# Which engine makes the low halves of the gate's weights: GpSimd for all of them, or VectorE for those of the gate

## The chip, the cores and the metric

The kernel runs on one core of a Trainium2 chip. The metric is the device time of one execution in microseconds (us). The engines are TensorE (PE, its weight loads apart as PEld), VectorE (DVE), ScalarE (ACT), GpSimd (POOL) and SyncE (SP), which here only starts the loads of weights. Each engine works through its own list in order; they meet only at semaphores.

## The reference, cut to what matters

One layer of a hybrid decoder on x of 1 x 1024 x 1024, in float32:

```
z = rmsnorm(x);  u, q, k, v, g, gate_a, gate_b = split(z @ W_in)
y_A = GLU(gelu(S5(u)))            # 32 groups, one complex state of 64 per group, a scan over the sequence
y_B = rmsnorm(retention(q, k, v)) * silu(g)
h = x + (sigmoid(gate_a) * (y_A @ P_A) + sigmoid(gate_b) * (y_B @ P_B)) @ W_out
h = h + relu(rmsnorm(h) @ W_up)^2 @ W_down;  out = rmsnorm(h)
```

## The kernel before, in words

Every large product is made of three TensorE passes: each operand is held as a high part (the value rounded to the format fp32r) and a low part (value minus high part), and hi\*hi, hi\*lo and lo\*hi are summed. So each weight that arrives must be split. A load brings 128 x 1024 numbers into one of two slots of `stage`; GpSimd's `split` then rounds them into `w_hi` (a CAST, L422) and subtracts into `w_lo` (a TENSOR_TENSOR, L426). The subtraction counts up the semaphore `w_ready`. TensorE waits on `w_ready` before it uses a weight, and SyncE's load n waits until `w_ready` is n - 1, that is until the slot of two loads ago has been split.

`w_hi` and `w_lo` have two halves ("slots"). GpSimd may fill one only when TensorE has finished the products that read its old content; it waits for that on `out_ready` (`freed`).

The change lies in the stage of the gates, from 81 to 325 us. It runs in four batches b = 0 to 3. In each, TensorE computes eight gate products (gate 0 to 7), and between them the small products of the state space layer for 8 of its 32 groups. Gates 0 to 3 use one slot of weights (loads i = 0, 1 of the batch), gates 4 to 7 the other (i = 2, 3). So the weights i = 0, 1 of the next batch are split when gate 3 has ended, and i = 2, 3 when gate 7 has ended.

The state space work of a batch passes through several engines. VectorE's `prepare` builds matrices; TensorE turns them (`turn_ab`, `impulse`) and makes the inputs of the scan (`add_state`, L603); VectorE's `scan` multiplies them by phases (L1500 to L1503), runs eight TENSOR_TENSOR_SCAN (L1507), multiplies back (L1510, L1511) and writes the states `hst` (L1514, L1515); TensorE's `outputs` (L614, L620) wait for them. ScalarE sends the outputs through DRAM, and VectorE's `gelu` (L1523 to L1529) works on them, its last multiply (`y_raw`) after a sigmoid by ScalarE. Ahead of the first scan VectorE makes tables: coefficients (L1277 to L1487), and with `phases` the table `turn` (L1540 to L1556).

The `outputs` stand at a fixed place of TensorE's list: after gate 7 in batch 0, after gate 5 in batches 1 and 2, after gate 4 in batch 3. When `hst` isn't ready then, TensorE stands still, and the gates behind it do too. After batch 3 come the products of the GLU; their two loads of weights go through `split` on GpSimd, freed by gate 3 of batch 3.

VectorE's list in the stage, before: tables, `prepare(0)`, `phases`, then in a loop over b = 0 to 2 `scan(b)`, a wait for the outputs, `prepare(b + 1)`, `gelu(b)`; behind the loop `scan(3)` and the rest.

Of the kernel before, what the change touches and what calls it, by code (L numbers as in the profile page):

```python
# [12 lines left out]
F32 = mybir.dt.float32  # L13
# [3 lines left out]
ALU = mybir.AluOpType  # L17
# [30 lines left out]
LD_U, LD_GATE, LD_GLU, LD_PA, LD_RET, LD_PB, LD_OUT, LD_MLP = 0, 4, 20, 22, 26, 50, 58, 66  # L48
GR_U, GR_GATE, GR_GLU, GR_PA, GR_RET, GR_PB, GR_OUT, GR_MLP = 0, 1, 5, 6, 8, 16, 18, 20
# [51 lines left out]
def build(nc, t):  # L101
    with ExitStack() as ctx:
# [139 lines left out]
        hi_pool = sem("hi_pool")  # L242
# [168 lines left out]
        @block.gpsimd  # L411
        def _(pool):
            def split(ready, count, s, slot, u0, n_done, freed=None, quiet=None):

                if freed is not None:
                    pool.wait_ge(out_ready, freed)
                pool.wait_ge(ready, count)
                if not isinstance(n_done, int):
                    pool.sem_inc(tick_pool, 1)
                dst_hi = w_hi[:, slot, u0:u0 + 2, :].rearrange("p k c -> p (k c)")  # L420
                dst_lo = w_lo[:, slot, u0:u0 + 2, :].rearrange("p k c -> p (k c)")
                nc.gpsimd.tensor_copy(dst_hi, stage[:, s, :]).then_inc(hi_pool, 1)  # L422
                pool.wait_ge(hi_pool, n_done)
                if quiet is not None:
                    pool.wait_ge(x_scaled, quiet)
                nc.gpsimd.tensor_tensor(dst_lo, stage[:, s, :], dst_hi.bitcast(F32), ALU.subtract)\  # L426
                  .then_inc(w_ready, 1)

            def regular(n, gr, i, seen, freed, quiet=None):

                split(raw[n % 2], 16 * (seen + 1), n % 2, gr % 2, 2 * i, n + 1, freed=freed if i == 0 else None,
                      quiet=quiet)

            for i in range(4):
                regular(LD_U + i, GR_U, i, i // 2, None, quiet=4 if i == 0 else None)
            with pool.Fori(0, MT) as b:
                for i in range(4):
                    n = LD_GATE + i


                    freed = b * 8 + (OUT_GATE - 4 if i < 2 else OUT_GATE)
                    split(raw[n % 2], b * 32 + 16 * (n // 2 + 1), n % 2, (GR_GATE + i // 2) % 2, 2 * (i % 2),
                          b * 4 + (n + 1), freed=freed if i % 2 == 0 else None)
            for i in range(2):
                regular(LD_GLU + i, GR_GLU, i, (LD_GLU + i) // 2, OUT_GLU - 4)
            for j in range(2):
                for i in range(2):
                    n = LD_PA + 2 * j + i
                    regular(n, GR_PA + j, i, n // 2, OUT_GLU + 8 * j)
            with pool.Fori(0, HEADS) as h:  # L450
                for i in range(2):
                    n = LD_RET + i
                    split(raw[n % 2], h * 16 + 16 * (LD_RET // 2 + 1), n % 2, GR_RET % 2, 2 * i, h * 6 + (n + 1),
                          freed=h * 16 + (OUT_RET - 8) if i == 0 else None)
                for i in range(4):
                    n = LD_RET + 2 + i
                    split(raw_qkv[n % 2], h * 96 + 48 * (i // 2 + 1), n % 2, (GR_RET + 1) % 2, 2 * i, h * 6 + (n + 1),
                          freed=h * 16 + OUT_RET if i == 0 else None)
            g_slot = LD_RET // 2 + HEADS
            for base, gr in ((LD_PB, GR_PB), (LD_OUT, GR_OUT)):  # L460
                for j in range(2):
                    for i in range(4):
                        n = base + 4 * j + i
                        regular(n, gr + j, i, g_slot + (n - LD_PB) // 2, OUT_PB + 8 * (gr + j - GR_PB) - 8)
            with pool.Fori(0, N_FB) as f:
                for b in range(2):
                    for i in range(4):
                        n = LD_MLP + 4 * b + i
                        split(raw[n % 2], f * 64 + 16 * (g_slot + (n - LD_PB) // 2 + 1), n % 2, (GR_MLP + b) % 2,
                              2 * i, f * 8 + (n + 1), freed=f * 24 + (OUT_MLP - 8 + 8 * b) if i == 0 else None)  # L470


            pool.wait_ge(nf_in, 16)
            for p, c in enumerate((1, 3, 5)):
                pool.wait_ge(f_scaled, p + 1)
                nc.gpsimd.tensor_tensor(h_res[:, c, :], h_res[:, c, :], nf, ALU.mult).then_inc(f_done_pool, 1)
# [725 lines left out]
        def _(dve):  # L1202
# [4 lines left out]
            def lo_split(dst, src, hi):  # L1207
                V.tensor_tensor(dst, src, hi.bitcast(F32), ALU.subtract).then_inc(lo_done, 1)  # L1208

            def rstd(dst, a, width, done=None):  # L1210


                w = dst.shape[-1]
                bits, (tmp, m, y, y2) = rs_bits[:, 0:w], [rs_tmp[:, i, 0:w] for i in range(4)]
                V.tensor_scalar(m, a, -0.5 / width, -0.5 * EPS, ALU.mult, ALU.add)
                link(V.tensor_scalar(tmp, a, 1.0 / width, EPS, ALU.mult, ALU.add))
                link(V.tensor_scalar(bits, tmp.bitcast(I32), 1, None, ALU.arith_shift_right))
                link(V.tensor_scalar(y.bitcast(I32), bits, -1.0, 1597463007.0, ALU.mult, ALU.add))
                for step in range(3):
                    to = dst if step == 2 else y  # L1220
                    if w == 1:
                        link(V.tensor_scalar(y2, y, y, m, ALU.mult, ALU.mult))
                        ins = V.tensor_scalar(to, y2, 1.5, y, ALU.add, ALU.mult)
                    else:
                        link(V.tensor_tensor(y2, y, y, ALU.mult))
                        link(V.tensor_tensor(y2, y2, m, ALU.mult))
                        ins = V.scalar_tensor_tensor(out=to, in0=y2, scalar=1.5, in1=y, op0=ALU.add, op1=ALU.mult)
                    if step == 2 and done is not None:
                        ins.then_inc(done, 1)
                    else:  # L1230
                        link(ins)
# [12 lines left out]
            def lo_z(c):  # L1244
                for b in range(2):
                    n = 2 * c + b
                    dve.wait_ge(hi_done, SP_Z + n + 1)
                    lo_split(z_lo[:, 4 * b:4 * b + 4, c * P:(c + 1) * P],
                             aux[:, n % 4, :].rearrange("p (k s) -> p k s", k=4),
                             z_hi[:, 4 * b:4 * b + 4, c * P:(c + 1) * P])  # L1250
# [89 lines left out]

            lo_z(6)
            lo_z(7)

            V.tensor_tensor(ek1, ek, ek1, ALU.subtract)
            stt(th, sk, -h4[0], th, ALU.mult, ALU.add)
# [192 lines left out]
            def phases():  # L1538

                V.tensor_copy(turn[:, 0, :, 0], sr)  # L1540
                link(V.tensor_copy(turn[:, 1, :, 0], si))
                n = 1
                while n < NT:
                    if n in (8, 64):
                        unit(sr, si)
                    parts_of = 1 if n * 2 * PAIRS <= SEQ else 2
                    step_of = PAIRS // parts_of
                    for p0 in range(0, PAIRS, step_of):
                        ps = slice(p0, p0 + step_of)
                        src = turn[:, :, ps, 0:n]  # L1550
                        t1, t2 = [a[:, 0:2 * step_of * n].rearrange("p (r q n) -> p r q n", r=2, n=n) for a in (ta, tb)]
                        wr, wi = [a[:, ps].unsqueeze(1).unsqueeze(3).broadcast_to([P, 2, step_of, n]) for a in (sr, si)]
                        V.tensor_tensor(t1, src, wr, ALU.mult)
                        link(V.tensor_tensor(t2, src, wi, ALU.mult))
                        V.tensor_tensor(turn[:, 0, ps, n:2 * n], t1[:, 0], t2[:, 1], ALU.subtract)
                        link(V.tensor_tensor(turn[:, 1, ps, n:2 * n], t1[:, 1], t2[:, 0], ALU.add))  # L1556
                    squared_phase(sr, si, sr, si)
                    n *= 2
# [9 lines left out]
            tt(decay[:], decay[:], decay[:], ALU.mult)  # L1568
            tt(decay[:], decay[:], decay[:], ALU.mult)

            phases()
            with dve.Fori(0, MT - 1) as b:
                ch.enter(b, PER_BATCH)
                scan(b)
                dve.wait_ge(y_prod, b + 1)
                prepare(b + 1)
                gelu(b)
                ch.leave(MT - 1)
            scan(MT - 1)
            for m in range(MT - 1):  # L1580
# [248 lines left out]
```

## Time and profile before

| | us |
|---|---|
| median of 3 runs (1639.55 to 1641.78) | 1639.86 |
| the profiled execution's own time | 1641.72 |
| its span, from first to last instruction | 1639.9 |
| TensorE busy | 1557.7 (95% of the span) |
| VectorE busy | 741.6 (45%) |
| GpSimd busy | 474.5 (29%) |
| mean granted clock of TensorE | 0.981 of full speed |

The profiled execution is one of the slower ones: its time is 1.86 us above the median of the three runs. TensorE is nearly always busy, so what a change is worth is what it takes from or adds to the few gaps of TensorE. Rows of the trace name the line of the kernel, the engine, the operation, the tile written and the tiles read, partitions x elements, and in brackets how long the engine stood idle before and what it waited for.

### The profile page before, as it was taken

The page shows a single profiled execution, that of the slowest core. Times are in us where ns is not written, and L with a number is a line of the kernel's source. Part 1 is how long each engine was busy: PE and PEld are TensorE (multiplying, and loading weights), DVE is VectorE, ACT ScalarE, POOL GpSimd, SP SyncE. Part 2 cuts the span into 40 slices and gives each one's busy share as a digit, 9 for nine tenths or more (in the row PEclk, how much of TensorE's full clock was granted, in tenths as well). Part 3 has the DMA queues.
Part 4 walks back from the last instruction along what each step waited for, and adds up shares of the span by engine and source line. Part 5 has one row for each costly group of instructions (what it writes and reads, how often), then busy time and mean ns, then how long its engine had stood idle before and what let it go on. Part 6 is the DMA issues. An engine that isn't in the chain of part 4 may idle for free.

```text
span 1639.9 us, 20796 instructions
## 1 busy us (share of the span) xinstructions
PE 1557.7 (95%) x7608; PEld 1304.7 (80%) x7608; DVE 741.6 (45%) x1610; ACT 285.1 (17%) x583; POOL 474.5 (29%) x267
## 2 busy tenths in 40 slices
PE   5996999999999999889999999999999999999996
PEld 4785788789888888777888888888888888888884
DVE  6797655551554546366624722323222222222225
ACT  4110111210222222132102410202010101001013
POOL 1331142333131313312333305142333324150601
PEclk9997999999999999999999999999999999999998
DMA  5342343354110101102441102011111102020202
GB/s 170 109 122 75 88 124 108 110 190 144 40 52 26 51 26 49 53 8 88 168 180 52 50 2 77 26 54 49 51 51 47 55 26 77 13 90 0 90 0 102
DMA packets 94210, 118.64 MB, mean 72 GB/s; under 512 B 24528, under 2 KB 58448, under 8 KB 94160
## 3 DMA queue, kind: packets, MB, share of 16 engines
q1 hardware_dynamic: 62416, 78.49, 14.8%
q10 hardware_dynamic: 31744, 39.48, 7.6%
q8 instruction: 32, 0.52, 0.1%
q14 instruction: 18, 0.15, 0.0%
HBM read 96.05 MB, written 20.97 MB: 71 GB/s over the span
## 4 chain that ended last, share of the span: by engine, by line
PE 84%; DVE 9%; SPq 2%; ACT 1%; issue 1%; ACTq 1%; DMA 1%; POOL 0%; DVEq 0%
PE acc L483 26%; PE acc L484 26%; PE acc L485 26%; SPq L343 1%; DVE tb L1507 1%; PE aux L721 1%; PE aux L727 1%; DVE rsn L1623 1%; DMA stage<-in_w_in 1%; PE aux L730 1%; PE aux L614 1%; DVE kvk L1626 1%; PE aux L620 1%; ACTq L951 1%; DVE y_raw L1529 0%
## 5 line engine op out<-in xcount | busy, mean ns | idle before, releaser
L422 POOL CAST w_hi<-stage 128x1024 fp32r<-128x1024 f32 x130 | 146.2, 1125 | 1068.9 <-PE acc L485 1028.4
L426 POOL TENSOR_TENSOR w_lo<-stage,w_hi 128x1024 fp32r<-128x1024 f32 x130 | 323.6, 2489 | 16.5 <-DVE x_in L1241 6.1
L483 PE MATMUL acc<-m_hi,w_hi 128*128 128x512 f32 x512 | 199.3, 389 | 0.0
L485 PE MATMUL acc<-m_hi,w_lo 128*128 128x512 f32 x512 | 199.2, 389 | 0.0
L484 PE MATMUL acc<-m_lo,w_hi 128*128 128x512 f32 x512 | 199.2, 389 | 0.0
L483 PE MATMUL acc<-w_hi,hid_hi 128*128 128x512 f32 x512 | 199.2, 389 | 0.0
L484 PE MATMUL acc<-w_lo,hid_hi 128*128 128x512 f32 x512 | 199.2, 389 | 0.0
L485 PE MATMUL acc<-w_hi,hid_lo 128*128 128x512 f32 x512 | 199.2, 389 | 0.0
L483 PE MATMUL acc<-z_hi,w_hi 128*128 128x512 f32 x448 | 179.4, 400 | 15.5 <-DVE z_lo L1208 10.8
L483 PE MATMUL acc<-w_hi,z_hi 128*128 128x256 f32 (+1 forms) x512 | 192.0, 375 | 0.0
L1764 DVE TENSOR_TENSOR h_res<-h_res,acc 128x512 f32<-128x512 f32 x128 | 87.9, 687 | 228.9 <-PE acc L485 228.9
L485 PE MATMUL acc<-z_hi,w_lo 128*128 128x512 f32 x448 | 176.2, 393 | 0.0
L484 PE MATMUL acc<-z_lo,w_hi 128*128 128x512 f32 x448 | 176.1, 393 | 0.0
L485 PE MATMUL acc<-w_hi,z_lo 128*128 128x256 f32 (+1 forms) x512 | 175.5, 343 | 0.0
L484 PE MATMUL acc<-w_lo,z_hi 128*128 128x256 f32 (+1 forms) x512 | 175.5, 343 | 0.0
L1208 DVE TENSOR_TENSOR hid_lo<-relu,hid_hi 128x512 fp32r<-128x512 f32 x64 | 44.9, 701 | 222.2 <-ACT hid_hi L863 222.2
L1173 ACT ACTIVATE relu<-acc 128x512 f32<-128x512 f32 x64 | 38.4, 600 | 565.7 <-PE acc L485 565.5
L483 PEld LDWEIGHTS acc<-z_hi,w_hi 128*128 128x128 f32 x448 | 85.4, 191 | 36.1 <-DVE z_lo L1208 11.9
L485 PEld LDWEIGHTS acc<-w_hi,hid_lo 128*128 128x128 f32 x512 | 96.1, 188 | 20.0
L483 PEld LDWEIGHTS acc<-w_hi,hid_hi 128*128 128x128 f32 x512 | 96.1, 188 | 19.9
L485 PEld LDWEIGHTS acc<-m_hi,w_lo 128*128 128x128 f32 x512 | 96.1, 188 | 19.9
L483 PEld LDWEIGHTS acc<-m_hi,w_hi 128*128 128x128 f32 x512 | 96.1, 188 | 19.9
(251 smaller groups left out, 2260.8 us busy)
## 6 DMA issues: line engine op xcount, KB each, us to landing
stage<-in_w_up SPq DMA_DIRECT2D x32, 512.0 KB, 3.6
stage<-in_w_down SPq DMA_DIRECT2D x32, 512.0 KB, 3.2
stage<-in_w_in SPq DMA_DIRECT2D x28, 512.0 KB, 3.7
gate_dram<-gate_t ACTq DMA_DIRECT2D x32, 256.0 KB, 2.0
x_in<-in_x SPq DMA_DIRECT2D x8, 512.0 KB, 8.9
stage<-in_w_in SPq DMA_DIRECT2D x32, 128.0 KB, 2.4
stage<-in_w_in SPq DMA_DIRECT2D x16, 256.0 KB, 3.0
gb_t<-gate_dram ACTq DMA_DIRECT2D x16, 256.0 KB, 2.7
```

Source lines behind the costliest of these rows:

```text
L343: sp.dma_start(coef[rows, i, :], t[name][0, gp::2, :].rearrange("g p -> p g"), allow_slow_non_contiguous=True).then_inc(lam_in, 16)
L422: nc.gpsimd.tensor_copy(dst_hi, stage[:, s, :]).then_inc(hi_pool, 1)
L426: nc.gpsimd.tensor_tensor(dst_lo, stage[:, s, :], dst_hi.bitcast(F32), ALU.subtract)\
L483: nc.tensor.matmul(out, s_hi, m_hi_, start=first, stop=False)
L484: nc.tensor.matmul(out, s_hi, m_lo_, start=False, stop=False)
L485: return nc.tensor.matmul(out, s_lo, m_hi_, start=False, stop=last)
L614: nc.tensor.matmul(aux[:, 2 + gp, q * P:(q + 1) * P], toep[:, gp * QP + q, :], u_blk[:, 2 * q + gp, :], start=(q == 0), stop=False)
L620: mm = nc.tensor.matmul(aux[:, 2 + gp, q * P:(q + 1) * P], mat[rows, q, 1:T + 1, :].rearrange("p t c -> p (t c)"), hst[rows, ri, q, 0:NT], ...
L721: nc.tensor.matmul(aux[:, 3, 0:DV], kvk[:, c % 2, :], vv[:, c % 2, :], start=True, stop=True)
L1173: nc.scalar.activation(relu[:, n % 2, :], acc[:, n % 4, :], ACT.Relu).then_inc(out_free, 1)
L1208: V.tensor_tensor(dst, src, hi.bitcast(F32), ALU.subtract).then_inc(lo_done, 1)
L1764: V.tensor_tensor(h_res[:, c, hs], h_res[:, c, hs], acc[:, n % 4, :], ALU.add)\
```

## The change

In the loop over the gate's loads GpSimd runs `cast` in place of `split`: it rounds, and doesn't subtract, nor does it wait for its own cast. VectorE makes the 16 differences, 128 x 1024 each, in `weight_lo`, which waits for the cast (`hi_pool`) and counts up `w_ready` in GpSimd's place. For batch 0 they stand at two places among the tables, and for batch b + 1 two behind `scan(b)` and two behind `gelu(b)`. GpSimd waits for the last of them before it goes on to the weights of the GLU.

```
+            def cast(ready, count, s, slot, u0, freed=None):
+                if freed is not None:
+                    pool.wait_ge(out_ready, freed)
+                pool.wait_ge(ready, count)
+                pool.sem_inc(tick_pool, 1)
+                dst_hi = w_hi[:, slot, u0:u0 + 2, :].rearrange("p k c -> p (k c)")
+                nc.gpsimd.tensor_copy(dst_hi, stage[:, s, :]).then_inc(hi_pool, 1)
...
-                    split(raw[n % 2], b * 32 + 16 * (n // 2 + 1), n % 2, (GR_GATE + i // 2) % 2, 2 * (i % 2),
-                          b * 4 + (n + 1), freed=freed if i % 2 == 0 else None)
+                    cast(raw[n % 2], b * 32 + 16 * (n // 2 + 1), n % 2, (GR_GATE + i // 2) % 2, 2 * (i % 2),
+                         freed=freed if i % 2 == 0 else None)
+            pool.wait_ge(w_ready, LD_GLU)
...
+            def weight_lo(n, slot, u0, done):
+                dve.wait_ge(hi_pool, done)
+                V.tensor_tensor(w_lo[:, slot, u0:u0 + 2, :].rearrange("p k c -> p (k c)"), stage[:, n % 2, :],
+                                w_hi[:, slot, u0:u0 + 2, :].rearrange("p k c -> p (k c)").bitcast(F32), ALU.subtract)\
+                 .then_inc(w_ready, 1)
...
             lo_z(6)
             lo_z(7)
+
+            def gate_lo(b, i):
+                n = LD_GATE + i
+                weight_lo(n, (GR_GATE + i // 2) % 2, 2 * (i % 2), b * 4 + (n + 1))
+
+            gate_lo(0, 0)
+            gate_lo(0, 1)
...
+            gate_lo(0, 2)
+            gate_lo(0, 3)
             phases()
             with dve.Fori(0, MT - 1) as b:
                 ch.enter(b, PER_BATCH)
                 scan(b)
+                gate_lo(b + 1, 0)
+                gate_lo(b + 1, 1)
                 dve.wait_ge(y_prod, b + 1)
                 prepare(b + 1)
                 gelu(b)
+                gate_lo(b + 1, 2)
+                gate_lo(b + 1, 3)
                 ch.leave(MT - 1)
             scan(MT - 1)
```

The first place is GpSimd's list, the body of the loop over the batches and the first weight of the GLU behind it. Before, each cast of the body is followed by its subtraction:

```order
L422 CAST w_hi<-stage 128x1024 [waits raw0]
L423 REGISTER_ALU
L426 TENSOR_TENSOR w_lo<-stage,w_hi 128x1024 [waits hi_pool]
L422 CAST w_hi<-stage 128x1024 [waits raw1]
L423 REGISTER_ALU
L426 TENSOR_TENSOR w_lo<-stage,w_hi 128x1024 [waits hi_pool]
L436 REGISTER_ALU
L436 COMPARE_AND_BRANCH
L422 CAST w_hi<-stage 128x1024 [waits raw0,out_ready]
L426 TENSOR_TENSOR w_lo<-stage,w_hi 128x1024 [waits hi_pool]
```

The same place of GpSimd's list with the change:

```order
L436 CAST w_hi<-stage 128x1024 [waits raw0]
L436 CAST w_hi<-stage 128x1024 [waits raw1]
L445 REGISTER_ALU
L445 COMPARE_AND_BRANCH
L422 CAST w_hi<-stage 128x1024 [waits raw0,out_ready,w_ready]
L426 TENSOR_TENSOR w_lo<-stage,w_hi 128x1024 [waits hi_pool]
```

The subtractions have left the loop; the GLU's split keeps its subtraction and has a wait on `w_ready` more.

The second place is VectorE's list between the tables of the coefficients and `phases`, before:

```order
L1282 TENSOR_TENSOR spin<-spin,coef 128x16 [waits chain_v] x2
L1282 TENSOR_TENSOR decay<-coef 128x16 [waits chain_v]
L1282 TENSOR_TENSOR decay<-decay 128x16 [waits chain_v] x2
L1540 COPY turn<-spin 128x16 [waits chain_v]
L1541 COPY turn<-spin 128x16
```

and with the change:

```order
L1299 TENSOR_TENSOR decay<-coef 128x16 [waits chain_v]
L1299 TENSOR_TENSOR decay<-decay 128x16 [waits chain_v] x2
L1223 TENSOR_TENSOR w_lo<-stage,w_hi 128x1024 [waits hi_pool,chain_v]
L1223 TENSOR_TENSOR w_lo<-stage,w_hi 128x1024 [waits hi_pool]
L1564 COPY turn<-spin 128x16
L1565 COPY turn<-spin 128x16
```

Two differences of batch 0 now stand ahead of `phases`.

The third place is VectorE's list at the end of the loop, where `gelu(b)` ends and the scan of the next batch begins (that of batch 3 in the rows), before:

```order
L1529 TENSOR_TENSOR y_raw<-y_ch,tb 128x8x128 [waits gelu_sig]
L1572 REGISTER_ALU [waits y_done]
L1572 COMPARE_AND_BRANCH
L1498 MEMSET hst 128x8
L1500 TENSOR_TENSOR ta<-aux,turn 128x1024 [waits x_state,chain_v]
```

and with the change:

```order
L1553 TENSOR_TENSOR y_raw<-y_ch,tb 128x8x128 [waits gelu_sig]
L1222 REGISTER_ALU [waits y_done]
L1223 TENSOR_TENSOR w_lo<-stage,w_hi 128x1024 [waits hi_pool]
L1222 REGISTER_ALU
L1223 TENSOR_TENSOR w_lo<-stage,w_hi 128x1024 [waits hi_pool]
L1598 REGISTER_ALU
L1598 COMPARE_AND_BRANCH
L1522 MEMSET hst 128x8
L1524 TENSOR_TENSOR ta<-aux,turn 128x1024 [waits x_state,chain_v]
```

Two differences now stand between a gelu and the next scan.

## Rows read from the trace of the kernel before

**Rows 1.** Who waited for whom, whole span: total us, times, longest.

```profile
PE aux L614 <- DVE hst L1515: 19.6, 3, 14.9
```

**Rows 2.** Chain that ended last, TensorE's outputs (batches 0, 1, 3): start, us.

```profile
145.29 3.79 PE aux L614 x16
...
192.26 2.05 PE aux L614 x16
194.30 1.99 PE aux L620 x32
...
295.02 1.79 PE aux L614 x16
```

**Rows 3.** Timeline of VectorE, tables of batch 0, and two rows undisturbed: start, us.

```profile
54.95 0.17 DVE L1344 TENSOR_TENSOR coef<-coef 128x16 f32<-128x16 f32 x1
...
83.67 0.91 DVE L1439 MEMSET toep<- 128x1024 f32 x1 [9.43 <-ACT cti L908]
84.61 1.53 DVE L1466 TENSOR_TENSOR car<-ctr,pwr 128x576 f32<-128x576 f32 x1
...
107.91 2.62 DVE L1554 TENSOR_TENSOR tb<-turn,spin 128x256 f32<-128x256 f32 x1
...
115.89 0.42 DVE L1555 TENSOR_TENSOR turn<-ta,tb 128x256 f32<-128x256 f32 x1
...
131.80 2.32 DVE L1458 TENSOR_TENSOR spin<-coef 128x16 f32<-128x16 f32 x1
...
152.18 0.76 DVE L1466 TENSOR_TENSOR car<-ctr,pwr 128x576 f32 x1 [6.95 <-PE aux L620]
```

**Rows 4.** Timeline of GpSimd, at four places of the stage: start, us.

```profile
59.28 1.04 POOL L422 CAST w_hi<-stage 128x1024 fp32r<-128x1024 f32 x1 [11.92 <-PE acc L485]
...
106.67 1.04 POOL L422 CAST w_hi<-stage 128x1024 fp32r<-128x1024 f32 x1 [18.27 <-PE acc L485]
...
184.03 2.39 POOL L426 TENSOR_TENSOR w_lo<-stage,w_hi 128x1024 fp32r<-128x1024 f32 x1
...
289.65 1.04 POOL L422 CAST w_hi<-stage 128x1024 fp32r<-128x1024 f32 x1 [17.30 <-PE acc L485]
```

**Rows 5.** Timeline of VectorE: the same subtraction for y, three in a row.

```profile
304.84 3.50 DVE L1208 TENSOR_TENSOR y_hl<-y_raw,y_hl 128x1024 fp32r<-128x1024 f32 x3 [11.75 <-ACT y_hl L863]
```

**Rows 6.** Timeline of VectorE, batch 1: last gelu multiply, eight scans, one of them alone.

```profile
173.89 2.22 DVE L1529 TENSOR_TENSOR y_raw<-y_ch,tb 128x1024 f32 x1 [6.47 <-ACT tb L970]
...
180.93 7.35 DVE L1507 TENSOR_TENSOR_SCAN tb<-decay,ta 128x128 f32<-128x128 f32 x8
...
184.15 2.55 DVE L1507 TENSOR_TENSOR_SCAN tb<-decay,ta 128x128 f32<-128x128 f32 x1
```

**Rows 7.** Timeline of ScalarE: gate 3 of batch 1; seven transfers, batches 2 and 3.

```profile
179.09 0.60 ACT L925 ACTIVATE gate_t<-acc 128x512 f32<-128x512 f32 x1 [4.75 <-PE acc L485]
...
223.08 4.58 ACTq L951 DMA_DIRECT2D toep<-toep  x7
...
272.91 5.35 ACTq L951 DMA_DIRECT2D toep<-toep  x7
```

**Rows 8.** Page, DMA issues: count, KB each, median us to landing.

```profile
stage<-in_w_in SPq DMA_DIRECT2D x28, 512.0 KB, 3.7
```

**Rows 9.** Timeline of VectorE, `scan(3)`: its first and some later instructions.

```profile
281.80 0.07 DVE L1498 MEMSET hst<- 128x8 f32 x1 [0.25 <-DVE y_raw L1529]
...
285.75 2.63 DVE L1507 TENSOR_TENSOR_SCAN tb<-decay,ta 128x128 f32<-128x128 f32 x8
...
289.68 2.10 DVE L1511 TENSOR_TENSOR aux<-tb,turn 128x1024 f32<-128x1024 f32 x1
...
292.41 0.68 DVE L1515 TENSOR_TENSOR hst<-ta,aux 128x512 f32<-128x512 f32 x1
```

**Rows 10.** Busy us by stretch: PE, PEld, DVE, ACT, POOL, then granted PEclk, DMA share, GB/s.

```profile
39.00:44.00 5.00, 0.42 (x3) 0.04 (x1) 4.67 (x13) 0.00 (x0) 3.49 (x3) 0.76 0.90 210
...
145.30:152.00 6.70, 6.70 (x49) 6.35 (x50) 0.00 (x0) 0.05 (x1) 0.00 (x0) 0.59 0.00 0
```

## The prediction

> **What bounds the kernel now.** TensorE is busy for 95% of the span, so I first read who waits for whom and keep only the waits of TensorE. One matters in the stage that the change touches: the `outputs` (L614) wait for VectorE's `hst` three times, 19.6 us in all, 14.9 of them once [rows 1]. The chain that ended last says where: the outputs of batch 0 start at 145.29, those of batch 1 at 192.26, those of batch 3 at 295.02 [rows 2]. The long wait is that of batch 0; batches 1 and 2 share the other 4.7 us; batch 3 has none. So TensorE waits for VectorE's tables and scans, and the next view is VectorE's timeline. There the reader is to see instructions that take far longer than their like: a product of 128x576 took 1.53 us at 84.61 and 0.76 at 152.18; one of 128x256 took 2.62 at 107.91 where 115.89 shows 0.42; one of 128x16 took 2.32 at 131.80 where 54.95 shows 0.17 [rows 3]. GpSimd's timeline gives the cause: at each such place it is splitting weights. A TENSOR_TENSOR_SCAN that started at 184.15 took 2.55 us, and GpSimd's subtraction that started at 184.03 took 2.39 [rows 4, 6]: the scan waited it out. The eight scans of batch 1 took 7.35 us, those of batch 3, with GpSimd idle, 2.63 [rows 6, 9].
>
> **Batch 0: the chain from the tables to the outputs.** VectorE starts it at 83.67, when ScalarE's copy frees the space [rows 3], and works without a pause until the outputs. Eight of its rows ahead of the scan are stretched in this way, the first at 84.61, the last at 131.80 [rows 3]; with their undisturbed likes subtracted they lose 0.77 + 2.21 + 0.77 + 2.20 + 0.73 + 2.08 + 0.85 + 2.15 = 11.8 us. The change takes the subtractions out. What is left of GpSimd here are casts of 1.04 us [rows 4]. The two for gates 4 to 7 of batch 0 end at about 83, ahead of the chain. The two freed by gate 3 of batch 0 come at 106.67 as now [rows 4] and can hold VectorE for 1.04 each: 2.0 us lost. The last two, which come at 130.6 now, need a load that waits for the first difference behind `scan(0)`, so they come after that scan. VectorE pays for two differences ahead of `phases`. The trace has the same subtraction on VectorE, of y: three took 3.50 us, 1.17 each [rows 5]; two are 2.3. So `hst` is earlier by 11.8 - 2.0 - 2.3 = **7.5 us**, and since all of the 14.9 us is waiting for it, TensorE gains it whole. Bounds: 4.7 if the two casts cost what two subtractions of 2.39 do [rows 4], 9.5 if they meet no instruction that they hold up.
>
> The first two differences of batch 0 cost nothing. They hold VectorE from 54.95, where the next table row stands, until the cast that starts at 59.28 has ended and two differences and a second cast have passed, to about 64: 9 us. That stretch ended in 9.43 us of idle time [rows 3, 4], and the tables there lose less to GpSimd than now. Without that cover it would be up to 9 us on the chain just costed.
>
> **Batches 1 and 2.** Both are alike. The scan gets two differences in front, 2.3 us, and loses the collision with GpSimd's two splits: 7.35 - 2.63 = 4.7 us [rows 6, 9]. The casts that replace them now wait for loads that start only when the differences release `stage`; a load lands in 3.7 us [rows 8], so they fall on the scan's first instructions, which read PSUM and aren't stretched now. `hst` is earlier by 2.4 us, the wait was half of 4.7, so it goes: **2.3 us** each, 4.6 together. Bounds: 0.4 each if both casts arrive late and hit the scans (2 x 1.04, less than 0.1 of slack), 2.3 at most, for then TensorE has no wait left to lose. Does TensorE wait for the differences instead? Gate 4 needs them: `y_raw` ends at 176.1, two differences later it is 178.5, and gate 3 ends at 179.09 [rows 6, 7]. No, by 0.6 us, and the first half of the weights is ready 1.2 us sooner. Loads of the next weights, queued behind them on SyncE, have a whole half batch.
>
> **Batch 3.** Here nothing was to be gained and the two differences are in the way. The GLU's split stays on GpSimd with its subtraction; it starts at 289.65, when gate 3 ends [rows 4]. The scans of batch 3 ran from 285.75 to 288.38, just ahead of it; only one later instruction was caught (289.68, 2.10 us) [rows 9]. With 2.4 us in front, the eight scans begin at 288.15 and five have run when the split comes. From then on I let the engines take turns, one whole instruction each, as the rows at 184 show. GpSimd has a cast, a subtraction, a cast, a subtraction: 2 x (1.04 + 2.39) = 6.9 us [rows 4]. Three scans of 0.33 fit between. So VectorE has its scans behind it and is free at 289.8 + 6.9 + 1.0 = 297.7; L1510 and L1511 follow, 1.3 each by the 288.38 to 289.68 that the first took, and the writes of `hst`, 1.3 (291.78 to 293.09): 301.5. TensorE is ready at 295.02 [rows 2, 9]. **It waits 6.4 us.** Bounds: 0 if the split came after the scan, 7.5 if VectorE is a further microsecond late.
>
> TensorE's clock must be told apart. Between 39 and 44 us TensorE had 0.42 us of work, a gap under 5 us, and the mean granted clock there was 0.76: it had fallen to the lower level (1.2 GHz of 2.4) inside the gap. After the gap of 14.9 us the stretch of the outputs was granted 0.59 and took 6.6 us (49 matmuls in a stretch of 6.70), against 2.05 + 1.99 = 4.0 in batch 1 [rows 2, 10]. So a gap of 6.4 us may cost from 0 to **2.6 us** behind it. The nearest row is the shorter gap, and that did drop, so I take 2.6. In batch 0 the gap shrinks to 7.4 us, which is longer still, so its cold start stays.
>
> The Trainium skill has a rule that speaks against more two-input work on VectorE beside GpSimd (SBUF — State Buffer, "Who interferes with whom"): an instruction with two SBUF inputs and a GpSimd instruction that reads SBUF lock each other out for a whole instruction, in order of issue, and aren't merely slowed. The scan at 184.15, 2.55 us beside a subtraction of 2.39, agrees [rows 4, 6]. By the rule batch 3 waits the 6.4 us above; if the two only halved each other's speed, the 5.1 us of VectorE's work still open at 289.65 would take at most twice that until GpSimd is done, to 299.7, a wait of 4.7.
>
> **Sum.** 7.5 + 4.6 - 6.4 - 2.6 = 3.1 us saved. The profiled execution took 1641.72, 1.86 above the median of the runs, and its span of 1639.9 is the median almost exactly; I subtract from the median: 1639.86 - 3.1 = 1636.8. What a measurement can tell from no change is 0.2%, 3.3 us, so the forecast sits just inside.
>
> **Rivals.**
> A, the forecast, 1636.8: the gains come, and batch 3 gives most back.
> B, batch 3 hardly collides. ScalarE's seven transfers ahead of the last gelu took 5.35 us in batch 3 and 4.58 in batch 2, one of them being long [rows 7]. If that hiccup of 0.8 is chance and doesn't return, the scans begin at 287.4 and one is left when the split comes. Taking turns again, VectorE is done at 289.75 + 1.04 + 0.33 + 2.39 + 1.3 + 1.04 + 1.3 + 1.3 = 298.4, the wait is 3.4 us, and after so short a gap I let the clock stay up. 7.5 + 4.6 - 3.4 = 8.7: 1631.2. Against it: the other batches have no such long transfer, so it may belong to the place in the program.
> C, late casts: loads take longer than 3.7 us, the casts of batches 1 and 2 hit the scans, and those waits shrink by 0.4 each only. 7.5 + 0.8 - 9.0 = -0.7: 1640.6, no change. For it: 3.7 is a median [rows 8]. Against: little else loads then.
> D, slower: a difference of weights costs VectorE what it costs GpSimd, 2.39 us in place of 1.17. Two more of 1.2 stand in each chain: batch 0 gains 5.1, batches 1 and 2 gain nothing, batch 3 waits about 8 (its scans start 2.4 us later still, and GpSimd's turns end at the same time) + 2.6. Net 5.5 lost: 1645.4. It decides from about 1.6 us a difference, where gain and loss balance. Against it: the same operation on y took 1.17 [rows 5]. That the change doesn't do what it says isn't open: the rows of the lists show the subtractions moved.
>
> **How the numbers follow.** A 0.46, B 0.28, C 0.14, D 0.12. A has about half of its weight beyond 3.3 us (the clock may stay up, or the casts at 106.67 cost less). So faster: 0.23 + 0.28 = 0.51; same: 0.23 + 0.12 = 0.35 with most of C; slower: D and the rest of C, 0.14. The range leaves out D and the far edges of B and C: 1629.8 to 1641.0. A by itself holds 1634 to 1639.
>
> **What would show it.** VectorE's tables should lose their 2 us rows, the first outputs start near 137.8, and `hst` no longer hold up TensorE in batches 1 and 2. The outputs of batch 3 should follow a gap of about 6 us, with scans of over 1 us beside GpSimd's split of the GLU's weights, and a granted clock of about half behind it. A difference should show 1.1 to 1.3 us. I am wrong if that gap is missing (B), if gate 4 of a batch waits for a difference, or if the casts lie in the scans.

## The result and the profile after

| | before | after |
|---|---|---|
| median of 5 runs each, us | 1639.55 (1637.80 to 1641.78) | 1630.16 (1624.96 to 1633.55) |
| the profiled execution's own time | 1641.72 | 1633.55 |
| its span | 1639.9 | 1631.8 |
| VectorE busy | 741.6 | 736.3 |
| GpSimd busy | 474.5 | 433.9 |

The ratio after to before is 0.9936, 95% interval 0.9911 to 0.9962: faster by 0.4 to 0.9%. The profiled execution of after is the slowest of its five runs, 3.4 us above their median, so the two profiles differ by 8.2 us and the medians by 9.4.

First the waits, for the whole span, and then for the stretch of batch 3 (us in all, times, longest); they answer to [rows 1]:

```profile
PE aux L624 <- DVE hst L1539: 10.2, 3, 7.0
...
PE aux L624 <- DVE hst L1539: 2.8, 1, 2.8
```

19.6 us of waiting for `hst` are now 10.2: 7.0 in batch 0 (14.9 before), 0.4 in batch 1, none in batch 2 (2.3 each before) and 2.8 in batch 3 (none before). No wait of TensorE for a difference of the gate's weights is listed. The chain that ended last has the outputs of batches 0 to 3, as [rows 2] has them of before:

```profile
136.71 3.78 PE aux L624 x16
140.49 3.04 PE aux L630 x32
181.93 2.05 PE aux L624 x16
...
234.92 2.05 PE aux L624 x16
...
285.17 3.07 PE aux L624 x16
288.24 2.55 PE aux L630 x32
```

The outputs of batch 0 come 8.6 us earlier, those of batch 1 10.3, those of batch 3 9.9 (295.02 to 285.17). Part of it goes again directly: batch 3's outputs take 3.07 + 2.55 = 5.6 us where they took 1.79 + 1.99 = 3.8 before, the 1.79 in [rows 2] and the 1.99 in the row behind it:

```profile
296.81 1.99 PE aux L620 x32
```

VectorE's timeline after shows the work of the change:

```profile
83.00 0.91 DVE L1463 MEMSET toep<- 128x1024 f32 x1 [6.73 <-ACT cti L918]
83.95 0.76 DVE L1490 TENSOR_TENSOR car<-ctr,pwr 128x576 f32<-128x576 f32 x1
...
97.25 2.36 DVE L1223 TENSOR_TENSOR w_lo<-stage,w_hi 128x1024 fp32r<-128x1024 f32 x2
...
106.20 1.01 DVE L1579 TENSOR_TENSOR turn<-ta,tb 128x128 f32<-128x128 f32 x1
107.13 1.12 DVE L1580 TENSOR_TENSOR turn<-ta,tb 128x128 f32<-128x128 f32 x1
...
174.52 3.43 DVE L1531 TENSOR_TENSOR_SCAN tb<-decay,ta 128x128 f32<-128x128 f32 x8
...
266.51 2.21 DVE L1553 TENSOR_TENSOR y_raw<-y_ch,tb 128x1024 f32 x1 [10.83 <-ACT tb L980]
268.84 2.36 DVE L1223 TENSOR_TENSOR w_lo<-stage,w_hi 128x1024 fp32r<-128x1024 f32 x2
...
275.11 3.43 DVE L1531 TENSOR_TENSOR_SCAN tb<-decay,ta 128x128 f32<-128x128 f32 x8
...
277.34 1.20 DVE L1531 TENSOR_TENSOR_SCAN tb<-decay,ta 128x128 f32<-128x128 f32 x1
...
278.57 3.24 DVE L1534 TENSOR_TENSOR ta<-tb,turn 128x1024 f32<-128x1024 f32 x1
281.85 1.95 DVE L1535 TENSOR_TENSOR aux<-tb,turn 128x1024 f32<-128x1024 f32 x1
...
296.85 3.50 DVE L1218 TENSOR_TENSOR y_hl<-y_raw,y_hl 128x1024 fp32r<-128x1024 f32 x3 [11.74 <-ACT y_hl L873]
```

Two differences take 2.36 us. The product of 128x576 that took 1.53 in [rows 3] takes 0.76, and the rows of over 2 us are gone from the tables; two short ones of about 1 us are left, beside the casts at 106.00. In batch 3 one scan is stretched, the eighth, with 1.20 us, and then the two multiplies behind the scans, 3.24 and 1.95 us; the second took 2.10 in [rows 9] as well, the first 1.23 before. The last row answers to [rows 5]: 304.84 has become 296.85, 8.0 us earlier at the end of the stage. GpSimd's timeline shows what stood beside them:

```profile
106.00 2.11 POOL L436 CAST w_hi<-stage 128x1024 fp32r<-128x1024 f32 x2 [23.60 <-PE acc L495]
...
173.10 1.04 POOL L436 CAST w_hi<-stage 128x1024 fp32r<-128x1024 f32 x1 [27.73 <-DMA stage<-in_w_in]
176.62 1.05 POOL L436 CAST w_hi<-stage 128x1024 fp32r<-128x1024 f32 x1 [2.48 <-DMA stage<-in_w_in]
...
277.11 1.16 POOL L422 CAST w_hi<-stage 128x1024 fp32r<-128x1024 f32 x1 [23.23 <-PE acc L495]
278.34 2.39 POOL L426 TENSOR_TENSOR w_lo<-stage,w_hi 128x1024 fp32r<-128x1024 f32 x1
280.67 2.04 POOL L422 CAST w_hi<-stage 128x1024 fp32r<-128x1024 f32 x1
282.79 3.21 POOL L426 TENSOR_TENSOR w_lo<-stage,w_hi 128x1024 fp32r<-128x1024 f32 x1
```

The GLU's split starts 2.0 us after the scans of batch 3 (277.11 against 275.11), where the prediction had 1.5. Its last two instructions are themselves longer than their 1.04 and 2.39. The second cast of batch 1, at 176.62, falls into the scans that began at 174.52. ScalarE's seven transfers ahead of the last gelu took 5.07 us (5.35 in [rows 7]):

```profile
260.31 5.07 ACTq L961 DMA_DIRECT2D toep<-toep  x7
```

Windows in the columns of [rows 10], one for the outputs of batch 0, one for batch 3's gap, one behind it:

```profile
136.70:143.60 6.90, 6.89 (x49) 6.55 (x50) 2.36 (x2) 0.04 (x1) 1.04 (x1) 0.57 0.50 151
282.40:285.20 2.80, 0.04 (x2) 0.03 (x1) 2.68 (x3) 0.60 (x1) 2.72 (x2) 1.00 0.63 241
285.20:291.00 5.80, 5.80 (x49) 5.46 (x50) 0.00 (x0) 0.16 (x1) 0.80 (x1) 0.71 0.28 93
```

Batch 0 still starts at a low granted clock (0.57; 0.59 before), and so does batch 3 (0.71), after a gap of only 2.8 us.

### The profile page after: what moved, and what is told of

It reads as the page before. It is cut to its first block, busy times and chain, and to the rows that moved or that the text cites. A ratio compares the mean times of both kernels' runs of the same rounds, so it can differ in the third digit from the quotient of the medians.

```text
span 1631.8 us, 20790 instructions
## 1 busy us (share of the span) xinstructions
PE 1559.8 (96%) x7608; PEld 1306.3 (80%) x7608; DVE 736.3 (45%) x1626; ACT 284.6 (17%) x583; POOL 433.9 (27%) x251
## 4 chain that ended last, share of the span: by engine, by line
PE 85%; DVE 9%; SPq 2%; ACT 1%; ACTq 1%; issue 1%; DMA 1%; POOL 0%; DVEq 0%
PE acc L493 26%; PE acc L495 26%; PE acc L494 26%; SPq L343 1%; PE aux L731 1%; PE aux L737 1%; DVE rsn L1653 1%; PE aux L624 1%; DMA stage<-in_w_in 1%; PE aux L740 1%; PE aux L630 1%; DVE kvk L1656 1%; ACTq L961 1%; DVE tb L1531 1%; SPq L340 0%
## 5 line engine op out<-in xcount | busy, mean ns | idle before, releaser
L422 POOL CAST w_hi<-stage 128x1024 fp32r<-128x1024 f32 x114 | 128.1, 1124 | 915.9 <-PE acc L495 873.6
L426 POOL TENSOR_TENSOR w_lo<-stage,w_hi 128x1024 fp32r<-128x1024 f32 x114 | 280.6, 2462 | 15.2 <-DVE x_in L1258 6.1
L494 PEld LDWEIGHTS acc<-w_lo,hid_hi 128*128 128x128 f32 x512 | 96.1, 188 | 20.0
```

Source lines behind the costliest of these rows:

```text
L494: nc.tensor.matmul(out, s_hi, m_lo_, start=False, stop=False)
```

## The experiments

Each edit is against the kernel after. The extra products of e2, e3, e6, e9 and e10 only rewrite scratch tiles that the scan fills anew; no run leaves work out.

**e1: GpSimd splits the GLU's weights only when the last scan is over.**

```
             pool.wait_ge(w_ready, LD_GLU)
+            pool.wait_ge(scanned, MT)
```

> The changed kernel, but GpSimd waits for the states of the last scan before it splits the GLU's weights, which are needed only three gates later. Theory (the two differences cost time in batch 3 only because they push the scans under GpSimd's split): VectorE's scan has 10.4 us undisturbed from its first instruction, so the states are ready 0.8 us before TensorE is, the gap of 2.8 us ahead of the outputs of batch 3 goes, and with it the low clock behind it; 1625 to 1628 us, ratio to the kernel before about 0.9915. Rival (the differences cost time by their own length, or the gap is not what the split makes): the gap stays above 2 us, time as with the change, ratio about 0.9936.

Median 1624.06 us; ratio to before 0.9899 (0.9885 to 0.9914). The scans of batch 3 in VectorE's timeline, and its outputs in the chain:

```profile
273.36 2.63 DVE L1532 TENSOR_TENSOR_SCAN tb<-decay,ta 128x128 f32<-128x128 f32 x8
```

```profile
281.16 1.79 PE aux L625 x16
```

The scans take their 2.63 us, the outputs have no gap ahead of them and run at full clock (granted 1.00), and TensorE waits for no weight of the GLU behind them. The states stand ready 1.3 us before the outputs; 0.5 of that is a shorter stretch of ScalarE's transfers (4.56 us, 5.07 in after), so the gap would be gone without it too. The collision was the whole loss in batch 3. Its gap and its clock are 2.8 + 1.8 = 4.6 us in the traces; the ratio fell from 0.9936 (and 0.9946 in e5, below) to 0.9899, that is by 6 to 8 us. The rest isn't shown to be the wait's: batch 0's outputs, for one, took 5.5 us for after's 6.8 behind the same gap of 7.0, and in e5, with no edit, 5.7.

**e2: two products more in front of the last scan. e3: the same with e1's wait.**

```
                 ch.leave(MT - 1)
+            for _ in range(2):
+                tt(ta[:], ta[:], tb[:], ALU.mult)
             scan(MT - 1)
```

> The changed kernel with two more VectorE instructions of 128x1024 (scratch only, about 1.25 us each) in front of the last scan, so that all eight scans meet GpSimd's split of the GLU's weights. Theory (the engines take turns, one whole instruction each): GpSimd's four instructions of 6.9 us pass with one scan between each two; the states are ready 8.2 us after gate 4 instead of 2.8, and the clock falls in the gap more often; 1635 to 1638 us, ratio about 0.998. Rival (the delay is only handed on): the gap grows by 2.5 us, to 5.3; about 1633 us, ratio 0.996.

> Both edits: two more VectorE instructions in front of the last scan, and the GLU's split held back until its states are written. Theory (the collision costs, not the length): the states are ready 10.4 us after the scan's first instruction, 1.7 us after gate 4, so a gap of 1.7 us in place of 8.2; 1627 to 1630 us, ratio about 0.993. Rival (length alone): as in the run without the held-back split, a gap of 5 us or more, ratio 0.996 to 0.998.

e2: 1636.68 us, ratio 0.9978 (0.9968 to 0.9988); e3: 1626.62 us, 0.9914 (0.9901 to 0.9926). The first of batch 3's outputs in TensorE's timeline of e2, with the gap in brackets:

```profile
289.21 3.68 PE L624 MATMUL aux<-u_blk,toep 128*128 128x128 f32 x16 [7.19 <-DVE hst L1539]
```

The same in e3:

```profile
284.07 2.05 PE L625 MATMUL aux<-u_blk,toep 128*128 128x128 f32 x16 [1.76 <-DVE hst L1540]
```

Both kernels hold the same work; only the turns are missing in e3. The gap falls from 7.2 to 1.8, the clock behind it stays up, and the median is 10.1 us lower; gap and clock of batch 3 are 7.0 of it. The added 2.5 us by themselves cost 2.6 by the medians and a gap of 1.8 in the trace (e3 against e1). It isn't the length of VectorE's chain that costs most, but where it lies beside GpSimd.

**e9 and e10: one product more, of 128x1024 and of 128x640; e6: one of 128x256.** They ask whether the delay passes on as it is or the gap jumps.

```
                 ch.leave(MT - 1)
+            tt(ta[:], ta[:], tb[:], ALU.mult)
             scan(MT - 1)
```

> The changed kernel with one short VectorE instruction (128x256 of scratch, 0.45 us) in front of the last scan, so that the scans stand to GpSimd's split as the prediction had them. Theory (turns of whole instructions): two or three scans are left when the split begins, each waits for one of GpSimd's instructions, and the gap in batch 3 jumps from 2.8 to between 5 and 6.5 us; 1633 to 1637 us, ratio about 0.9965. Rival (the delay is handed on as it is): gap 3.3 us, time within 0.5 us of the changed kernel's.

> VectorE gets one product of 128x1024 (about 1.3 us, scratch tile only, nothing left out) ahead of the last scan, where the kernel after has none and e2 had two. Turn-taking theory: the scans begin 0.5 to 1.0 us before GpSimd's split of the GLU weights instead of 1.9 to 2.0, five or fewer scans are done when it comes, the other scans and L1534 and L1535 each wait out one GpSimd instruction, the scan group grows from 3.43 to 5 us or more, and the gap before the outputs of batch 3 is 6 to 7.2 us, 2 to 3 times the 1.3 that were added. Rival, that VectorE's delay passes on as it is: gap 2.8 + 1.3 = 4.1. Time: 3 to 5 us above the kernel after.

> One product of 128x640 (about 0.85 us) ahead of the last scan. Turn-taking theory: scans begin about 1.1 us before the split, four to six of them done; the remaining ones take turns; gap 4.5 to 7 us. Rival, delay passed on as it is: gap 3.6. If ScalarE's seven transfers take 4.57 instead of 5.1 in the profiled execution, everything stands 0.5 us earlier and the gap is 3 to 5.

e6: 1631.56 us, ratio 0.995 (0.9932 to 0.9967), gap 2.7; its transfers took 4.57 us, which made up for the added product, so its scans stood as in after and it decided nothing. e9: 1634.47, 0.9958 (0.9941 to 0.9975), gap 6.4. e10: 1632.5, 0.9944 (0.9928 to 0.9961), gap 6.3. VectorE's timeline in e9, first the eight scans as a group, then four of them alone:

```profile
276.59 8.51 DVE L1531 TENSOR_TENSOR_SCAN tb<-decay,ta 128x128 f32<-128x128 f32 x8
...
277.56 1.19 DVE L1531 TENSOR_TENSOR_SCAN tb<-decay,ta 128x128 f32<-128x128 f32 x1
...
278.68 2.56 DVE L1531 TENSOR_TENSOR_SCAN tb<-decay,ta 128x128 f32<-128x128 f32 x1
...
281.16 1.19 DVE L1531 TENSOR_TENSOR_SCAN tb<-decay,ta 128x128 f32<-128x128 f32 x1
...
282.27 2.51 DVE L1531 TENSOR_TENSOR_SCAN tb<-decay,ta 128x128 f32<-128x128 f32 x1
```

GpSimd's split in e9:

```profile
277.26 1.22 POOL L422 CAST w_hi<-stage 128x1024 fp32r<-128x1024 f32 x1 [23.24 <-PE acc L495]
278.56 2.40 POOL L426 TENSOR_TENSOR w_lo<-stage,w_hi 128x1024 fp32r<-128x1024 f32 x1
280.90 1.17 POOL L422 CAST w_hi<-stage 128x1024 fp32r<-128x1024 f32 x1
282.15 2.35 POOL L426 TENSOR_TENSOR w_lo<-stage,w_hi 128x1024 fp32r<-128x1024 f32 x1
```

One scan waits out one GpSimd instruction, pair by pair: 1.19 beside 1.22, 2.56 beside 2.40, 1.19 beside 1.17, 2.51 beside 2.35. And the gap jumps: scans 2.0 us ahead of the split give 2.8, scans 0.8 ahead (e10; 276.54 against 277.34) give 6.3, scans 0.67 ahead 6.4. Beyond the jump it grows slowly: e2's scans began 0.73 behind the split (277.44 against 276.71), and its gap is 7.2, not the 8.2 expected, for the first cast fell on L1526 and L1527, which kept their 0.69 and 0.68. The rival's 3.6 and 4.1 are refuted. No run has its scans between 2.0 and 0.8 ahead.

**e4: half of the change.** VectorE makes the differences of gates 4 to 7 only; GpSimd splits those of gates 0 to 3 whole.

```
+                    if i == 0:
+                        pool.wait_ge(w_ready, b * 4 + LD_GATE)
+                    if i < 2:
+                        split(raw[n % 2], b * 32 + 16 * (n // 2 + 1), n % 2, (GR_GATE + i // 2) % 2, 2 * (i % 2),
+                              b * 4 + (n + 1), freed=freed if i % 2 == 0 else None)
+                    else:
+                        cast(raw[n % 2], b * 32 + 16 * (n // 2 + 1), n % 2, (GR_GATE + i // 2) % 2, 2 * (i % 2),
+                             freed=freed if i % 2 == 0 else None)
...
-            gate_lo(0, 0)
-            gate_lo(0, 1)
...
-                gate_lo(b + 1, 0)
-                gate_lo(b + 1, 1)
```

> Half of the change: VectorE makes the differences of gates 4 to 7 only, GpSimd splits the weights of gates 0 to 3 whole, as before. Theory (the gain comes from the subtractions that GpSimd no longer makes beside the tables and scans; those freed by gate 3 are the larger part): batch 0 wins about 3 us, the scans of batches 1 and 2 meet both the two differences in front and GpSimd's splits, so each gap grows from 2.3 to about 4.7, batch 3 loses as with the change; 1643 to 1648 us, ratio about 1.003. Rival (every moved subtraction is worth the same): half of the gain, about 1635 us, ratio 0.997.

Median 1647.47 us; ratio 1.0043 (1.0028 to 1.0057): this half alone is slower than before. Its waits for `hst`, and two rows of VectorE's timeline, a small one of the tables and the scans of batch 2:

```profile
PE aux L630 <- DVE hst L1543: 21.4, 4, 11.3
```

```profile
112.04 2.36 DVE L1485 TENSOR_TENSOR spin<-coef 128x16 f32<-128x16 f32 x1
...
238.61 7.49 DVE L1535 TENSOR_TENSOR_SCAN tb<-decay,ta 128x128 f32<-128x128 f32 x8
```

The subtractions of gates 0 to 3 still fall on the tables at 107 to 114 and on the scans (7.49 us for eight, as in [rows 6]), and the two differences in front of each scan come on top: gaps of 11.3, 4.5, 4.1 and 1.5. That is 1.8 us more than before, and the three longer ones each have a low clock behind them: 190 to 250 us was granted 0.95. The wait that the edit adds on GpSimd isn't what holds its splits: in batches 1 and 2 they start at 177.22 and 237.13, when their loads land.

**e5: the kernel after once more**, beside e6 to e8.

> The changed kernel itself once more, beside the others on one chip. Theory (the size of the gap ahead of the outputs of batch 3 hangs on some tenths of a microsecond, and the clock falls in it or not): 1626 to 1633 us, ratio 0.991 to 0.996, a gap between 2 and 7 us in batch 3. Rival (the first result was off): outside of that.

Median 1629.75 us, ratio 0.9946 (0.9927 to 0.9965); its profile has the gap of 7.0 and that of 2.8 again, with transfers of 5.09. So 2.8, not 6.4, in both profiles of this kernel.

**e7: e1, and the second pair of batch 0's differences moved into VectorE's idle time ahead of its wait for ScalarE's copy. e8: e7, and GpSimd's casts for gates 0 to 3 of batch b, from 1 on, wait until scan b - 1 is over.** e7:

```
             pool.wait_ge(w_ready, LD_GLU)
+            pool.wait_ge(scanned, MT)
...
+            gate_lo(0, 2)
+            gate_lo(0, 3)
             dve.wait_ge(ct_ready, 1)
...
-            gate_lo(0, 2)
-            gate_lo(0, 3)
             phases()
```

e8 has in addition, in the body of GpSimd's loop (batch 0 written out ahead of it):

```
+                    if i == 0 and not isinstance(b, int):
+                        pool.wait_ge(scanned, b)
```

> The changed kernel with GpSimd's split of the GLU's weights held back until the last scan is done, and the two differences of batch 0 that stood ahead of the phase tables moved ahead of VectorE's wait for ScalarE's copy, where it stood idle for 6.7 us. Theory (what VectorE does between that copy and the outputs of batch 0 is paid by TensorE one for one): the differences overhang the idle time by about 0.9 us in place of 2.36 on the chain, the gap ahead of the first outputs shrinks from 7.0 to 5.5 us; 1622 to 1625 us, ratio about 0.989. Rival (that gap is set by something else): 7.0 us as before, time as with the held-back split alone, ratio 0.9899.

> As the run with the early pair, and GpSimd's two casts that fell among the phase tables (106 us) wait for the end of the scan ahead of them. Theory (casts beside two-input instructions cost VectorE a whole cast each): the tables lose 1.6 to 1.9 us less, the gap ahead of the first outputs shrinks to about 3.8 us and the clock may stay up behind it; 1618 to 1623 us, ratio about 0.987. Rival (casts are short enough to be hidden): as the run with the early pair.

e7: 1629.0 us, ratio 0.9926 (0.9912 to 0.994). The idle time was not free: the two differences waited for the casts and ended after ScalarE's copy, so that the chain of the tables started late, as VectorE's rows show:

```profile
82.59 3.16 DVE L1224 TENSOR_TENSOR w_lo<-stage,w_hi 128x1024 fp32r<-128x1024 f32 x2 [5.19 <-POOL w_hi L436]
...
85.92 0.91 DVE L1466 MEMSET toep<- 128x1024 f32 x1 [0.16 <-issue]
```

85.92 stands against 83.05 in e1. Of that, 1.1 is a delay of the whole execution (ScalarE's copy starts at 83.10 against 82.00) and 1.8 the differences' own: of the 2.4 us saved later 0.5 is left, and the first gap is 6.5 where e1 has 7.0 and 5.5 was expected. Most of what e7 lost against e1 lies behind this stage (see the medians below). e8: **1620.25 us**, ratio 0.9885 (0.9869 to 0.9902), faster than both kernels; from e1's 0.9899 the intervals don't tell it apart. The one wait for `hst` that is left in it:

```profile
PE aux L629 <- DVE hst L1546: 4.8, 1, 4.8
```

Its outputs of batches 0 and 3 in the chain:

```profile
134.78 3.78 PE aux L629 x16
...
279.12 1.79 PE aux L629 x16
```

With the casts held back no row of the tables is stretched any more; the two that stood among them at 106 now follow the first scan, at 135.07. Batch 0 still starts cold after its 4.8 us (3.78), where 3.8 us of gap and perhaps a full clock were expected. Whether e8 needs the early pair of e7 no run tells.

## Why the prediction was right or wrong

The direction was right and 1630.16 lies at the lower edge of the range, but three times the forecast 3.1 us were saved. Term by term, from the two profiled executions:

| term | forecast | measured | from |
|---|---|---|---|
| start of the stage | 0 | +0.7 | 83.67 to 83.00; not the change's, for GpSimd's first cast for the gates is as early, 59.28 to 58.62 |
| batch 0, gap | +7.5 | +7.9 | 14.9 to 7.0 |
| batch 0, outputs | 0 | -0.2 | windows, 6.70 to 6.90 |
| batches 1 and 2, gaps | +4.6 | +4.2 | 4.6 to 0.4 |
| batch 3, gap | -6.4 | -2.8 | 0 to 2.8 |
| batch 3, clock | -2.6 | -1.8 | 3.78 to 5.62 us |
| sum | 3.1 | 8.0 | 304.84 to 296.85 |

**The step that failed** is the term of batch 3, "It waits 6.4 us" and the 2.6 behind it: 9.0 in the sum, 4.6 measured. The mechanism was right and the size off, because the prediction put the scans 1.5 us ahead of the split and they stood 2.0 ahead. 0.3 of that is the transfers (5.07, not the 5.35 of [rows 7]), and 0.1 to 0.2 the two differences, which lengthened the way from `y_raw` to the scans from 6.35 to 8.60, that is by 2.25, not 2.4. Half a microsecond can matter so much because of the jump that e9 and e10 show. In after one scan was left when the split came. It, L1534 and L1535 waited out a cast, a subtraction and a cast and lost 0.8, 2.0 and 0.7 us; the last subtraction, at 282.79, held up none, for the two writes of `hst` beside it took their 0.69 and 0.68. In e9 and e10 five scans were left, and four of them waited out all four instructions. Their start is 1.2 to 1.3 us later, their gap 3.5 to 3.6 us longer: the 2.3 between is one subtraction. By this count two scans left would be enough for the whole split, so the prediction's three lie on the far side of the jump; that is worked out from these rows, since no run has its scans 1.5 ahead. (The terms of that wait, added again, give 301.6 and 6.6 us, not 301.5 and 6.4; at half speed it would be 4.8, not 4.7.) Rival B counted one scan left, as it came out, and its wait of 3.4 is near the 2.8.

**B's reason and its objection.** B held the long transfer for chance; the prediction answered that it "may belong to the place in the program". Both are half right: in batch 3 the seven transfers took 5.07 to 5.45 us in seven of the profiles after (among them 5.09 in e5, 5.32 in e2, 5.45 in e10) and 4.56 or 4.57 in the other four, e1, e4, e6 and e7. It is there more often than not, and can be missing. In after it was there, but shorter. B's other assumption, that the clock stays up after a gap of 3.4 us, fell: it dropped after 2.8. That B's 8.7 us come near the measured 8.0 is partly luck, for it left out the 1.8 us of the clock and counted 0.6 too much for the gap.

**Batch 0.** 7.5 forecast, 7.9 measured. The two differences cost 2.36 (2.3), the casts at 106 stretched two rows to 1.01 and 1.12, that is by some 1.6 where like rows take 0.28 (2.0). The cold start stayed. The first two differences cost nothing, as forecast: they ended at 62.86, and that stretch still ended in 6.73 us of idle time.

**Batches 1 and 2.** 4.6 forecast, 4.2 measured, but for another reason in part: the first cast of each pair fell on the scan's first instructions, as forecast, but the second came late, as rival C had it (in batch 1 it waited for its load until 176.62 and met one scan: 3.43 for eight, 0.8 more than the 2.63). It cost little since the waits of 2.3 had already gone. C's loss was two scans of 1.04; there was one.

**D** is refuted: a difference took 1.18, not 2.39. That batch 3 loses by the GLU's split alone is shown by e1, and that the gain needs the moved subtractions of gates 0 to 3 by e4.

The rule of the Trainium skill that the prediction drew on (SBUF — State Buffer, "Who interferes with whom") held: e9's scans of 2.56, 1.19 and 2.51 us lie on instructions of 2.40, 1.17 and 2.35, so VectorE waits for whole instructions and isn't slowed to half.

**The medians.** 8.2 us separate the profiles, 9.4 the medians; of the 5 us between forecast and profile, 4.4 are batch 3's. The 1.2 us between the profiles' difference and the medians' is less than the runs of one kernel spread. The same kernel took 1624.96 us at a mean granted clock of 0.988 and 1633.55 at 0.983, in five runs of after, and before went from 1637.37 to 1643.03 in the 13 runs that stood beside e5 to e8. Where two profiles could be compared, what moves is the clock in stretches that the change does not touch: e7's retention stage, 400 to 1000 us, was granted 0.98, e1's 0.99, and e7 lost 4 of its 5.3 us against e1 behind the stage of the gates. The window of e7:

```profile
400.00:1000.00 600.00, 576.90 (x2898) 490.12 (x2897) 302.09 (x845) 131.15 (x330) 157.92 (x89) 0.98 0.18 60
```

The same window of e1:

```profile
400.00:1000.00 600.00, 576.93 (x2916) 489.39 (x2915) 303.21 (x846) 130.25 (x327) 160.26 (x91) 0.99 0.19 60
```

No edit is needed for such a difference. The profiles of after and of e5 are of the same kernel, with the same gaps of 7.0 and 2.8 us; ScalarE's `y_hl` at the end of the stage stands at 295.69 and 295.34, yet the executions end 4.6 us apart. A window of after, and the same of e5:

```profile
545.00:590.00 45.00, 41.97 (x265) 38.83 (x264) 18.89 (x59) 7.77 (x25) 18.04 (x11) 0.92 0.25 70
```

```profile
545.00:590.00 45.00, 41.98 (x277) 38.27 (x275) 19.44 (x63) 8.36 (x26) 17.57 (x11) 1.00 0.24 70
```

On the other hand four of e7's five runs lie between 1628.64 and 1629.49 us, and three of e1's four between 1623.38 and 1624.41. Whether an earlier stage sets how often the clock drops in a later one, or it falls by chance, is open: no run here tells the two apart.

## What to carry to other kernels

Before moving work to an engine that shares the memory with another, lay the two timelines side by side and count the instructions of the waiting engine that remain when the other's burst comes: each of them may have to wait out one of the other's instructions, so a row of short ones loses most, and here a start 1.2 us later made the gap 3.5 us longer. One wait that puts the burst behind the scan may be the better edit: here it lowered the ratio to before from 0.9936 to 0.9899. What such waits would give the kernel before, with no work moved, no run tells. Where a cost has such an edge, forecast both sides of it.

## What the hardware showed unexpectedly

Eight scans of 2.63 us took 8.51 beside four GpSimd instructions of 7.1 us in all, and GpSimd's were hardly longer; but beside VectorE's multiplies of 128x1024 GpSimd's cast and subtraction grew too, from 1.04 to 2.04 and from 2.39 to 3.21. The granted clock was low behind a gap of 2.8 us (outputs of 5.6 us for 3.8) and not behind one of 1.8 in e3, whose first sixteen matmuls took 2.05, nor behind the 2.3 us of batches 1 and 2 before (2.05 and 1.99 [rows 2]). And VectorE's subtraction of two 128x1024 tiles takes 1.18 us where GpSimd's takes 2.39. Instructions of VectorE that read one operand from PSUM kept their time beside GpSimd here: the writes of `hst`, which read `ta` from SBUF and `aux` from PSUM, took 0.69 and 0.68 at 283.83 and 284.44 in after, beside the subtraction that began at 282.79.
